# Passage from the experts to the attention: who computes the first weight slice's low part, and in what order sums, transposes and PSUM reads go

### What is the reference?

```python
cs = jax.nn.silu(c)
for i in range(DEPTH):                                    # DEPTH = 2
    sh1, sc1, g1, sh2, sc2, g2 = jnp.split((cs @ ada_w[i] + ada_b[i])[:, None, :], 6, axis=-1)
    hm = x * (1.0 + sc1) + sh1
    y = multiscale_pool_mixer(hm, ...) if i == 0 else dilated_attention_mixer(hm, ...)
    x = layer_norm(ALPHA * x + (1.0 + g1) * y, ln1_g[i], ln1_b[i])
    hf = x * (1.0 + sc2) + sh2
    x = layer_norm(ALPHA * x + (1.0 + g2) * moe_ffn(hf, ...), ln2_g[i], ln2_b[i])
# dilated_attention_mixer begins with qkv = h @ w_in, w_in of 1024 x 9216
```

### What was edited?

GpSimd takes the first slice's low part, as soon as its high part is there; VectorE, which did it between the normalisation and `ada_final(12)`, waits for it only ahead of the second slice. TensorE does the four sums in a row, then both transposes. VectorE moves both tiles out of PSUM before it computes the low part of the first.

```diff
@@ GpSimd
             gain(pool, G, step, 0)
+            pool.wait_ge(w_hi, 1)
+            slice_lower(G, 0)
             pool.wait_ge(y_read, 4 * TT)
             load_gate(1, 0)
@@ VectorE
-            slice_low(0)
             for n in range(12, 16):
                 ada_final(n)
             dve.wait_ge(sum_read, 16)
             for t in range(TT):
...
                 last.then_inc(h_ready, 1)
+            for t in range(TT):
                 for half in range(2):
                     ks = slice(4 * half, 4 * half + 4)
                     dve.wait_ge(hT_act, 5 + 2 * t + half)
...
+            dve.wait_ge(w_lo, 1)
             slice_low(1)
             slice_low(2)
@@ TensorE
             for n in range(12, 16):
                 ada(n)
-            ada_sum(12)
-            ada_sum(13)
+            for n in range(12, 16):
+                ada_sum(n)
             transpose_h(2, 0)
-            ada_sum(14)
-            ada_sum(15)
             transpose_h(2, 1)
 
             pe.wait_ge(sum_read, 16)
             keep_clock(20, 6)
```

### What does the profiler show before the change?

How to read it: one execution, slowest core, us unless ns; L and a number is a source line. 1 busy time by engine, 2 the same in 40 slices (tenths; PEclk the granted TensorE clock), 3 DMA queues, 4 the chain that set the end, 5 groups by cost and what they waited for, 6 DMA issues and landing times.

```text
span 1455.4 us, 18024 instructions
## 1 busy us (share of the span) xinstructions
PE 1405.8 (97%) x6980; PEld 770.7 (53%) x6982; DVE 611.5 (42%) x1173; ACT 400.9 (28%) x630; POOL 46.1 (3%) x38
## 2 busy tenths in 40 slices
PE   8999999999999999999999999799999999999994
PEld 4645444444444444487888887454444444444442
DVE  1776222222222312378878678652222222222215
ACT  1323211212121211253555445421211212121211
POOL 0000200000000000021000000002000000000000
PEclk9999999999999999999999999999999999999998
DMA  9997999999999999978347450669999999999991
GB/s 387 429 413 292 401 425 427 428 427 430 427 430 426 429 426 428 423 286 310 137 190 263 184 209 40 254 261 415 429 426 429 428 427 429 427 430 427 428 425 56
DMA packets 42599, 522.39 MB, mean 359 GB/s; under 512 B 4752, under 2 KB 4880, under 8 KB 7472
## 3 DMA queue, kind: packets, MB, share of 16 engines
q1 hardware_dynamic: 40880, 515.79, 85.0%
q0 software_dynamic: 1664, 5.83, 1.2%
HBM read 520.55 MB, written 1.05 MB: 358 GB/s over the span
## 4 chain that ended last, share of the span: by engine, by line
PE 90%; DVE 5%; DMA 3%; issue 1%; ACT 1%; SPq 0%; DVEq 0%
PE psum L1689 30%; PE psum L1739 16%; PE psum L1675 9%; PE psum L1666 8%; PE psum L1814 6%; PE psum L1815 3%; PE psum L1817 3%; DMA weights<-in_pool_w_out 2%; PE psum L1606 2%; PE psum L1577 2%; PE psum L1818 1%; PE psum L1725 1%; PE psum L1861 1%; PE psum L1540 1%; PE psum L1884 1%
## 5 line engine op out<-in xcount | busy, mean ns | idle before, releaser
L1689 PE MATMUL psum<-weights,slots_of_tokens 128*64 128x512 f32 x2048 | 450.9, 592 | 0.3 <-issue 0.2
L1689 PEld LDWEIGHTS psum<-weights,slots_of_tokens 128*64 128x64 f32 x2048 | 154.4, 137 | 284.9 <-issue 284.9
L1739 PE MATMUL psum<-weights,hidden_T 128*64 128x512 f32 x1024 | 233.8, 598 | 7.6 <-DVE slots_T L1298 7.6
L1307 DVE SCALAR_TENSOR_TENSOR slot_rows<-psum,slot_weight,slot_rows 128x512 fp32r<-128x512 f32 x128 | 96.1, 751 | 203.9 <-ACT slot_rows L878 203.9
L1292 DVE TENSOR_TENSOR hidden<-gate,psum 128x256 f32<-128x256 f32 x64 | 26.9, 420 | 346.7 <-ACT gate L869 346.7
L1739 PEld LDWEIGHTS psum<-weights,hidden_T 128*64 128x64 f32 x1024 | 71.4, 136 | 134.7 <-issue 134.7
L1666 PE MATMUL psum<-slot_matrix,h_parts 128*128 128x512 f32 x512 | 141.6, 403 | 0.0
L1675 PE MATMUL psum<-slot_rows,slots_T 128*128 128x512 f32 x512 | 135.3, 406 | 3.1 <-DVE slot_rows L1307 3.1
L1814 PE MATMUL psum<-h_transposed_parts,slice_parts 128*128 128x512 f32 x384 | 137.1, 401 | 0.0
L869 ACT ACTIVATE gate<-psum 128x256 f32<-128x256 f32 x64 | 24.6, 385 | 397.8 <-PE psum L1689 397.8
L1675 PEld LDWEIGHTS psum<-slot_rows,slots_T 128*128 128x128 f32 x512 | 91.1, 188 | 72.0 <-issue 50.3
(11 more groups left out here) (205 smaller groups left out, 1285.0 us busy)
## 6 DMA issues: line engine op xcount, KB each, us to landing
weights<-in_exp_w_gu SPq DMA_DIRECT2D x128, 2048.0 KB, 12.3
weights<-in_exp_w_down SPq DMA_DIRECT2D x62, 2048.0 KB, 10.5
weights<-in_attn_w_in SPq DMA_DIRECT2D x27, 1024.0 KB, 7.7
slots_of_tokens<-in_ada_w SPq DMA_DIRECT2D x11, 2048.0 KB, 9.2
weights<-in_ada_w SPq DMA_DIRECT2D x8, 2048.0 KB, 14.5
slice_raw<-in_attn_w_in SPq DMA_DIRECT2D x9, 1024.0 KB, 5.6
weights<-in_ada_w SPq DMA_DIRECT2D x8, 1024.0 KB, 17.3
weights<-in_pool_w_in SPq DMA_DIRECT2D x4, 1024.0 KB, 20.9
```

Source lines behind the costliest of these rows:

```text
L1307: V.scalar_tensor_tensor(yw[:, 1, c], PS[:, BD + half, :], wslot[:, 0:1], yw[:, 0, c].bitcast(F32), ALU.mult, ALU.subtract).then_inc(lo.yl, 1)
L1689: last = mm(PS[j * SLOTS:(j + 1) * SLOTS, BGU, :], XgT[ob][:, k, s0:s0 + SLOTS], gu_w(ws + j, k), start=k == 0, stop=k == KD - 1, tile_pos ...
L1739: last = mm(PS[j * SLOTS:(j + 1) * SLOTS, BD + half, :], HT[:, k, j * SLOTS:(j + 1) * SLOTS], dn_w(ws + j)[:, k, half * HALF:(half + 1) * ...
```

### How long did it take before?

| What | Value |
|---|---|
| time, median of 3 runs | 1459.62 us (1458.75 to 1459.72) |
| the profiled execution's own time | 1457.42 us |
| its span | 1455.4 us |
| TensorE busy | 1405.8 us (97%) |
| VectorE, ScalarE, GpSimd busy | 611.5, 400.9, 46.1 us |
| chain that ended last | 90% TensorE, 5% VectorE, 3% DMA |
| mean granted TensorE clock, 610.0 to 617.7 us | 1.00 |
| mean granted TensorE clock, 617.7 to 623.4 us | 0.79 |
| mean granted TensorE clock, 623.4 to 630.5 us | 0.69 |
| mean granted TensorE clock, 630.5 to 650.0 us | 1.00 |
| a subtraction of the low part on VectorE (L518, 128x2048) | 2282 ns (median) |
| a 128x1024 product on GpSimd (L510) | 2461 ns (mean) |
| ScalarE writes the first slice's high part (L903) | from 613.18 us, for 1.91 us |

### What happened to the run time?

Run time stayed within half a per cent, up by 0.16%.

The changed kernel takes 1460.79 us (median of 21 runs, 1458.61 to 1464.83), the kernel before 1458.97 us in 21 runs beside them. The ratio is 1.0016 with a 95% interval of 1.0008 to 1.0023: slower by 2.3 us (1.2 to 3.4).

A forecast was written before the change was run, and what follows sets the result against it. TensorE was taken to set the pace, its shift carried to the end: from 1 us gained to half a microsecond lost, likeliest 0.4 us gained, giving 1459.2 us, 8 times in 10 between 1457.6 and 1460.7.

The forecast's parts named there:

- The step that failed: On GpSimd beside the passage: its subtraction needs about 5 us from 615.1, done near 620, well ahead of any need.
- The bound: TensorE never rests at the passage and sets the pace into the second experts; a shift is carried to the end.
- The term of the new order: TensorE's sums and transposes before the dummies: 1.95 + 2.2 + 1.95 + 1.95 = 8.05 us against 7.5.
- The rival named for the slower side: TensorE's passage: one-column sums lower the clock sooner, projections start 3.5 us later, 1463 us; slower by over 0.2%: 0.06.

### Why was the prediction wrong?

The forecast was 1459.2 us, 0.4 us less than the 1459.62 us that stood for the kernel before, in a range of 1457.6 to 1460.7; the changed kernel measured 1460.79 us, slower than the kernel before (1458.97 us beside it) by 2.3 us (1.2 to 3.4). "The passage" below is the time from TensorE's first modulation sum to the first projection; the "dummies" are the matmuls of `keep_clock`.

**The main cause.** GpSimd's subtraction of two SBUF tensors, 4.54 us long, was put beside VectorE's normalisation of the first tile. There VectorE computes the norm's shift, 128x1 from two SBUF tensors, 0.16 us long before; it now took 3.56 us and ended 0.02 us after GpSimd's instruction. ScalarE, which normalises the tile with that shift, stood idle for 4.17 us until it came (0.77 before); ScalarE's copies of what the second pair of sums reads came behind that, and TensorE waited 1.95 us for the copies. The projections started 14.96 us after the first sum instead of 12.85. With the shift computed from one tensor and a per-partition scalar (in every norm of the kernel), and nothing else altered, it took 0.21 us, the passage 11.26 us, and the kernel ran 2.3 us (1.0 to 3.6) faster than before. Of the 3.70 us between these two passages the wait is 1.95; the rest is TensorE's own work, which ran for 6.8 us at the lower clock instead of 3.4 (worked out below): the second sums and the transposes took 3.00 and 3.65 us behind the wait, 1.93 and 2.83 us without it.

**The step that failed** is the sentence that GpSimd needs about 5 us from 615.1 and "is done near 620, well ahead of any need". The size was right (4.54 us). It looked only at when the result was wanted, and not at whom GpSimd holds up while it works. It counted on the change taking 2.28 us off VectorE at no cost, whereas VectorE paid 3.4 us, earlier and on the path. The profile before could have told: in it a VectorE subtraction that meets a GpSimd product takes 4.38 us instead of 2.28, and the next GpSimd product 4.32 us instead of 2.37.

**The bound was right.** The prediction held that TensorE sets the pace through the passage and that a shift there is carried to the end. In the changed kernel VectorE's third half of `h`'s low part, which the first projection needs, was there near 632.5 us, half-way through this pair, and so before that projection at 633.31:

```profile
631.85 1.29 DVE L1355 TENSOR_TENSOR h_transposed_parts<-residual_or_h,h_transposed_parts 128x512 fp32r<-128x512 f32 x2 [0.48 <-ACT h_transposed_parts L927]
```

In all five changed kernels the measured time follows the passage within its interval:

| kernel | dummies start, us after the first sum | projections start | against before | at the lower clock, us | measured time against before |
|---|---|---|---|---|---|
| before | 7.71 | 12.85 | | 6.8 | |
| the change | 10.63 | 14.96 | +2.11 | 6.8 | +2.3 (1.2 to 3.4) |
| the subtraction back on VectorE | 7.24 | 11.40 | -1.45 | 3.4 | -0.4 (-2.0 to +1.2) |
| GpSimd's subtraction alone | 10.32 | 16.15 | +3.30 | 10.2 | +3.1 (1.8 to 4.4) |
| the change, shift from one tensor | 6.65 | 11.26 | -1.59 | 3.4 | -2.3 (-3.6 to -1.0) |
| the change, subtraction in four pieces | 6.59 | 11.26 | -1.59 | 3.4 | -2.2 (-3.5 to -0.9) |

Each passage is that of a single traced execution, each time is from all runs. From the projections' start to the end the six traced executions took 824.1 to 826.4 us, so the whole spans of single traces don't show these gains (1456.2 us with the shift from one tensor, 1455.4 before). The column on the clock is worked out from granted clocks in windows of 0.5 us; the level is 1.00 (2.4 GHz) or 0.50 (1.2 GHz) in all but the windows in which it changes.

**The term of the new order was sized too high for a kernel in which VectorE is not held up.** The sum of 8.05 us for sums and transposes had the second sums at 2.2 us and both transposes at the lower clock (1.95 each). Where VectorE was not held up, the second sums took 1.93 to 2.03 us and both transposes together 2.78 to 3.50 us, and sums and transposes ended 6.4 to 7.2 us after the first sum. Part of the excess lies in the sum itself: it adds lengths that overlap, and sets them against 7.5 us of elapsed time; the four lengths before add up to 7.93 us. In the changed kernel, behind the wait, the second sums and transposes did run mostly at the lower clock, and the lengths add up to 1.95 + 3.00 + 3.65 = 8.60 us.

The windows of the kernel before, of the change, of the subtraction back on VectorE and of the shift from one tensor, in this order (busy us and counts of PE, PEld, DVE, ACT and POOL, then granted clock, DMA share, GB/s):

```profile
617.70:623.40 5.70, 5.70 (x45) 5.69 (x42) 4.58 (x15) 2.39 (x4) 0.53 (x1) 0.79 1.05 431
623.40:630.50 7.10, 6.88 (x26) 3.76 (x28) 5.45 (x14) 5.88 (x13) 0.00 (x0) 0.69 0.84 350
```

```profile
617.70:623.40 5.70, 3.75 (x32) 3.01 (x25) 5.27 (x7) 2.40 (x4) 3.34 (x2) 0.96 1.04 428
623.40:630.50 7.10, 6.88 (x31) 5.89 (x33) 4.48 (x20) 4.62 (x10) 0.00 (x0) 0.55 0.92 381
```

```profile
617.70:623.40 5.70, 5.70 (x45) 5.63 (x42) 4.95 (x17) 2.44 (x5) 0.59 (x1) 0.81 1.05 430
623.40:630.50 7.10, 7.05 (x35) 4.45 (x35) 5.25 (x13) 6.98 (x14) 0.00 (x0) 0.91 0.85 357
```

```profile
617.70:623.40 5.70, 5.70 (x54) 4.88 (x43) 3.71 (x18) 3.77 (x7) 3.46 (x2) 0.98 1.05 430
623.40:630.50 7.10, 6.88 (x30) 4.04 (x30) 5.25 (x13) 6.66 (x13) 0.00 (x0) 0.78 0.94 389
```

With levels of 1.00 and 0.50, a mean of 0.79 over 5.70 us is 2.4 us at the lower level, and 0.69 over 7.10 us is 4.4: 6.8 us before, 6.8 with the change, 3.4 in the two others. The windows lie at fixed times of the span, and the first sum lies 0.06 to 0.81 us later in it than before. Counted from the first sum, windows of 0.5 us put the fall of the clock at 3.3 us before, 3.5 with the subtraction back on VectorE and 4.6 with the shift from one tensor, and the return at 10.1, 6.9 and 8.0 us. So the fall came hardly later in one of these two kernels and 1.3 us later in the other; in both the return came earlier. The dummies were shorter for it: 4.2 us where the full clock was back before they began, 4.6 where it came back 1.4 us into them, 5.14 before, where it came back 2.4 us into them.

The shorter passage is thus largely a shorter stretch at the lower clock: 3.4 us less of it at half speed is an estimated 1.7 us, against 1.45 to 1.59 measured. The same estimate with the waits added gives 1.95 us for the change (2.11 measured) and 1.48 + 1.7 = 3.2 us for GpSimd's subtraction alone (3.30). All three kernels with the new order and no hold show a stretch of 3.4 us instead of 6.8, but there is a single trace of each and of before; how much of the gain is the order and how much chance in the clock is not settled.

**The rival named for the slower side**, that the row of one-column sums lowers the clock sooner so that all of the work runs at the lower level, did not happen: with the subtraction back on VectorE, the same row of sums ended the passage sooner, not later, and in the four kernels with that row the clock fell 3.5 to 4.6 us after the first sum, against 3.3 before. In the changed kernel most of the second sums and the transposes did run at the lower level, but as they came after the wait.

**What stays open.** Whether GpSimd's subtraction is worth anything when it holds nobody up: the passage was 11.26 us with it (and the shift from one tensor) and 11.40 us without, which single traces can't tell apart, and the intervals of the times overlap. The earlier moves out of PSUM were not tried by themselves.

### What carries over to other kernels?

Before work goes to GpSimd, list the VectorE instructions that will run beside it and mark those with two tensor inputs in SBUF. Here such an instruction was held to the end of a GpSimd instruction that reads SBUF and had started first, however small it was: a 0.16 us operation on the path became one of 3.56 us. The block shows in a profile as an instruction far longer than its like, not as idle time, so compare an instruction's longest duration with its median where both engines are busy (4.38 us against 2.28 for VectorE's subtractions in the kernel before). Two cheap cures worked here: give the small operation a per-partition scalar instead of its second tensor (0.21 us), or cut GpSimd's instruction into pieces (four cost 4.98 us instead of 4.54, and the hold fell to 0.30 and 0.74 us).

### What did the runs show of the hardware?

The hold depends on the operand's form, not on its size: two tensors of one element per partition are held up for 3.4 us, while a 128x512 product with one input in PSUM beside the same GpSimd instruction takes its usual 0.69 us. GpSimd's own instruction was no longer for the encounter (4.54 us with VectorE waiting, 4.57 us with VectorE running). And the granted clock went differently in two traces with the same order of matmuls around it: it fell 3.5 us after the first sum with the subtraction on VectorE and 4.6 us after it with the shift from one tensor. The stretch at the lower clock was close to 3.4 us in both, 6.8 in the kernel before and in the changed one, and 10.2 with GpSimd's subtraction alone.
